# Moving the scaling of a float32 residual from ScalarE to VectorE in a two-layer decoder trunk

**Profiler page.** The page is one execution under the profiler, slowest core; times in us unless marked ns, Lnnn a source line. Parts: engine busy times, 40 slices in busy tenths (PEclk is TensorE's granted clock), DMA queues, the critical chain, the costliest instruction groups (busy, mean ns, idle before and its releaser), DMA issues.

```text
span 2583.4 us, 39454 instructions
## 1 busy us (share of the span) xinstructions
PE 2462.0 (95%) x16054; PEld 2344.8 (91%) x16054; DVE 915.0 (35%) x2028; ACT 627.0 (24%) x1352; POOL 504.9 (20%) x254
## 2 busy tenths in 40 slices
PE   6999998999999999998999798898999999999996
PEld 6988997999999999998998455798999999999995
DVE  3455534222322322327135445434322322322325
ACT  1223305121121022023101556505121121122122
POOL 2111214221211211213220000114221211211210
PEclk9999999999999999999999899999999999999998
DMA  5200412232232232222111956402232232232221
GB/s 161 72 22 32 119 33 66 74 122 65 81 113 70 84 105 76 92 92 82 54 58 59 274 191 250 143 33 66 78 118 70 80 109 76 87 97 81 87 76 70
DMA packets 77253, 240.12 MB, mean 93 GB/s; under 512 B 25168, under 2 KB 42192, under 8 KB 69328
## 3 DMA queue, kind: packets, MB, share of 16 engines
q1 hardware_dynamic: 60464, 167.65, 19.4%
q10 hardware_dynamic: 16688, 71.05, 9.5%
HBM read 224.78 MB, written 81.71 MB: 119 GB/s over the span
## 4 chain that ended last, share of the span: by engine, by line
PE 80%; issue 7%; DVE 6%; ACT 3%; POOL 2%; DMA 1%; SPq 1%; POOLq 0%; DVEq 0%; ACTq 0%
PE PS L1193 70%; POOL WS L458 2%; PE PS L1222 1%; PE PS L1471 1%; PE PS L1457 1%; DVE ZN L820 1%; PE PS L1483 1%; PE PS L1496 1%; PE PS L1522 1%; PE PS L1271 1%; PE PS L1238 1%; DMA KC<-in_kt 1%; DVE XS L785 1%; ACT X L539 1%; DMA WR<-in_w 1%
## 5 line engine op out<-in xcount | busy, mean ns | idle before, releaser
L1193 PE MATMUL PS<-XS,WS 128*128 128x384 f32 (+1 forms) x8208 | 1382.9, 328 | 33.8 <-DVE XS L785 19.5
L1193 PEld LDWEIGHTS PS<-XS,WS 128*128 128x128 f32 x8208 | 1355.5, 189 | 48.5 <-issue 36.1
L458 POOL TENSOR_TENSOR WS<-WR,WS 128x1024 fp32r<-128x1024 f32 x178 | 436.1, 2450 | 1900.2 <-DVE WS L798 1059.9
L1193 PE MATMUL PS<-HID,WS 128*128 128x384 f32 (+1 forms) x4608 | 765.4, 326 | 2.2 <-DVE X L995 2.1
L1193 PEld LDWEIGHTS PS<-HID,WS 128*128 128x128 f32 x4608 | 758.3, 188 | 4.6 <-DVE X L995 4.3
L621 ACT ACTIVATE RT<-PS 128x384 f32<-128x384 f32 (+1 forms) x192 | 91.0, 474 | 1113.3 <-PE PS L1193 1113.3
L976 DVE TENSOR_TENSOR HID<-ST,HID 128x384 fp32r<-128x384 f32 (+1 forms) x192 | 105.8, 551 | 632.2 <-ACT HID L627 632.2
L995 DVE TENSOR_TENSOR X<-X,PS 128x384 f32<-128x384 f32 (+1 forms) x336 | 177.5, 531 | 401.3 <-PE PS L1193 401.1
L625 ACT ACTIVATE ST<-RT 128x384 f32<-128x384 f32 (+1 forms) x192 | 97.5, 508 | 7.8
L627 ACT ACTIVATE HID<-ST 128x384 fp32r<-128x384 f32 (+1 forms) x192 | 97.5, 508 | 6.1
L471 POOL TENSOR_TENSOR XS<-X,XS 128x384 fp32r<-128x384 f32 (+1 forms) x72 | 69.0, 967 | 91.7 <-ACT XS L543 88.1
(11 more groups left out here) (166 smaller groups left out, 1220.4 us busy)
## 6 DMA issues: line engine op xcount, KB each, us to landing
WR<-in_w SPq DMA_DIRECT2D x178, 512.0 KB, 3.3
out_d_ks<-in_cache_d_k ACTq DMA_DIRECT2D x96, 340.0 KB
out_d_vs<-in_cache_d_v ACTq DMA_DIRECT2D x96, 340.0 KB
KC<-in_kt SPq DMA_DIRECT2D x16, 1024.0 KB, 9.7
VCD<-in_cache_d_v SPq DMA_DIRECT2D x16, 1024.0 KB, 7.2
TH<-in_th SPq DMA_DIRECT2D x4, 1024.0 KB, 8.2
KC<-in_kt SPq DMA_DIRECT2D x8, 512.0 KB, 6.5
VCD<-in_cache_d_v SPq DMA_DIRECT2D x32, 128.0 KB, 7.4
```

Source lines behind the costliest of these rows:

```text
L458: pool.tensor_tensor(WS[:, slot, 1, :], WR[:, raw, :], WS[:, slot, 0, :].bitcast(F32), ALU.subtract).then_inc(w_split, 1)
L1193: last = pe.matmul(out[:, 0:gw], WS[:, slot, a, (off + k) * P:(off + k + 1) * P], src[:, b, k, c0:c0 + gw], start=(n == 0), stop=(n == 3 * ...
```

**Timings so far.**

| what | value |
|---|---|
| median of 3 runs | 2587.49 us (2585.44 to 2594.78) |
| the profiled execution | 2585.44 us, its span in the trace 2583.4 us |
| granted TensorE clock, mean | 0.984 of full speed |

**Reference program.**

```python
def layer_norm(x, g, b):
    xf = x.astype(jnp.float32)
    mu = jnp.mean(xf, axis=-1, keepdims=True)
    var = jnp.mean(jnp.square(xf - mu), axis=-1, keepdims=True)
    return ((xf - mu) * lax.rsqrt(var + LN_EPS) * g.astype(jnp.float32) + b.astype(jnp.float32)).astype(x.dtype)

def squared_relu_mlp(x, w1, w2):
    return jnp.square(jax.nn.relu(x @ w1)) @ w2

# in trunk(), for each layer
        # even_mixer and odd_mixer end in:  mix = concatenate([...]) @ w_out + b_out
        x = layer_norm(DEEPNORM_ALPHA * x + mix, ln1_g[layer], ln1_b[layer])
        x = layer_norm(DEEPNORM_ALPHA * x + squared_relu_mlp(x, mlp_w1[layer], mlp_w2[layer]),
                       ln2_g[layer], ln2_b[layer])
```

**Change tried.** The alpha scaling and the mixer's bias leave ScalarE. In layer 0 VectorE scales four chunks of one group at a time, in place, ahead of the additions of the output projection. After each of the first three layer norms VectorE scales every chunk of X by alpha in place, once GpSimd has written its low part; the spilled X is thus already scaled. The bias is added in the same instruction that adds the product. The scaling instruction stands ahead of the "F" part of its quarter. The first step of the down projection is no longer written out by itself in VectorE's program, and the low split of the last group of the mixer's output now stands before the first addition of the output projection.

```diff
--- before.py
+++ after.py
@@ -209,7 +209,7 @@
         w_hi, w_split = sem("w_hi"), sem("w_split")
         p_mm, p_evac = sem("p_mm"), sem("p_evac")
         h_mm, h_evac, h_sq, hid_hi, hid_ready = sem("h_mm"), sem("h_evac"), sem("h_sq"), sem("hid_hi"), sem("hid_ready")
-        x_hi, x_split, res_ready = sem("x_hi"), sem("x_split"), sem("res_ready")
+        x_hi, x_split, x_scaled = sem("x_hi"), sem("x_split"), sem("x_scaled")
         ft_mm, ve_ready, std_ready, zn_ready = sem("ft_mm"), sem("ve_ready"), sem("std_ready"), sem("zn_ready")
         bt_mm, b_evac, b_hi, b_evac_odd = sem("bt_mm"), sem("b_evac"), sem("b_hi"), sem("b_evac_odd")
         dve_link, vt_mm, vt_evac = sem("dve_link"), sem("vt_mm"), sem("vt_evac")
@@ -357,7 +357,7 @@
                 weight(t)
 
             for g, (c0, gw) in enumerate(GROUP):
-                sp.wait_ge(b_evac, 24 + 8 * (g + 1))
+                sp.wait_ge(x_scaled, 24 + 8 * (g + 1))
                 sp.dma_start(io["spill"][:, :, c0:c0 + gw], X[:, :, c0:c0 + gw]).then_inc(spilled, 16)
             for t in range(T_OIN + 6, T_OIN + ODD_IN):
                 weight(t)
@@ -641,18 +641,7 @@
                 act.dma_start(dst.rearrange("a (k f) -> (a k) f", k=16),
                               src.rearrange("a (k f) -> (a k) f", k=16)).then_inc(copied, 16)
 
-            def residual(l, s):
-
-                for g, (c0, gw) in enumerate(GROUP):
-                    act.wait_ge(xr_in[g] if l else x0_in[s][g], 16)
-                    for j in range(4):
-                        m = 4 * s + j
-                        act.activation(X[:, m, c0:c0 + gw], X[:, m, c0:c0 + gw], ACT.Identity, scale=ALPHA,
-                                       bias=col((C_OBOUT if l else C_EBOUT) + m)).then_inc(res_ready, 1)
-
             def mlp(l, name, out):
-                residual(l, 0)
-                residual(l, 1)
                 for g in range(3):
                     for j in range(4):
                         ln_weave(2 * l, g, j)
@@ -798,6 +787,14 @@
                 dve.tensor_copy(WS[:, t % NSLOT, 0, :], WR[:, t % NRAW, :]).then_inc(w_hi, 1)
 
             def ln_weave(l, phase, quarter, parts="BF"):
+                if "B" in parts and 0 <= phase - 2 <= 2 and quarter > 0 and l < 3:
+                    g = phase - 2
+                    c0, gw = GROUP[g]
+                    for k in BACK_CHUNKS[quarter - 1]:
+
+                        dve.wait_ge(x_split, XS_LN[l] + 8 * g + k + 1)
+                        dve.tensor_scalar(X[:, k, c0:c0 + gw], X[:, k, c0:c0 + gw], ALPHA, None, ALU.mult)\
+                           .then_inc(x_scaled, 1)
                 if "F" in parts and 0 <= phase - 1 <= 2 and quarter > 0:
                     g, tt = phase - 1, quarter - 1
                     n = 9 * l + 3 * g + tt
@@ -949,6 +946,7 @@
                     a_slot(u - 12)
                     if g:
                         split_low(1, Y, (g - 1,), (j,))
+            split_low(1, Y, (2,))
 
             def out_super(l, s):
 
@@ -957,12 +955,16 @@
                     for j in range(4):
                         u = base + 12 * s + 4 * g + j
                         m = 4 * s + j
-                        dve.wait_ge(res_ready, 24 * l + 12 * s + 4 * g + j + 1)
+                        if l == 0 and j == 0:
+                            dve.wait_ge(x0_in[s][g], 16)
+                            half = X[:, 4 * s:4 * s + 4, c0:c0 + gw]
+                            link(dve.tensor_scalar(half, half, ALPHA, None, ALU.mult))
+                        if l == 1 and s == 0 and j == 0:
+                            dve.wait_ge(xr_in[g], 16)
                         dve.wait_ge(p_mm, u + 1)
-                        dve.tensor_tensor(X[:, m, c0:c0 + gw], X[:, m, c0:c0 + gw], taken(u)[:, 0:gw],
-                                          ALU.add).then_inc(p_evac, 1)
-                        if l == 0 and s == 0 and g == 0 and j < 2:
-                            split_low(1, Y, (2,), (j,))
+                        bias = col((C_EBOUT if l == 0 else C_OBOUT) + m)
+                        dve.scalar_tensor_tensor(out=X[:, m, c0:c0 + gw], in0=taken(u)[:, 0:gw], scalar=bias,
+                                                 in1=X[:, m, c0:c0 + gw], op0=ALU.add, op1=ALU.add).then_inc(p_evac, 1)
                         if g == 2:
                             w_high((T_EOUT if l == 0 else T_OOUT) + m + NSLOT)
                         if s == 1:
@@ -983,17 +985,13 @@
                         if weave is not None and g < 2:
                             ln_weave(weave, 3 + g, j)
 
-            def down_super(l, i, weave, first=False):
+            def down_super(l, i, weave):
                 for g, (c0, gw) in enumerate(GROUP):
                     for m in range(8):
                         v = 8 * g + m
                         dve.wait_ge(p_mm, 24 * i + (U_MLP[l] + v + 1))
-                        if first:
-                            dve.scalar_tensor_tensor(out=X[:, m, c0:c0 + gw], in0=X[:, m, c0:c0 + gw], scalar=ALPHA,
-                                                     in1=taken(v)[:, 0:gw], op0=ALU.mult, op1=ALU.add).then_inc(p_evac, 1)
-                        else:
-                            dve.tensor_tensor(X[:, m, c0:c0 + gw], X[:, m, c0:c0 + gw], taken(v)[:, 0:gw],
-                                              ALU.add).then_inc(p_evac, 1)
+                        dve.tensor_tensor(X[:, m, c0:c0 + gw], X[:, m, c0:c0 + gw], taken(v)[:, 0:gw],
+                                          ALU.add).then_inc(p_evac, 1)
                         if g == 2 and m % 2 == 1:
                             if weave is None:
                                 w_high_loop(i, T_MLP[l] + m // 2 + 2 * NSLOT)
@@ -1004,10 +1002,8 @@
 
             def mlp(l):
                 hidden_low(l, 0, 2 * l)
-                dve.wait_ge(x_split, XS_LN[2 * l] + 24)
-                down_super(l, 0, None, True)
-                hidden_low(l, 1, None)
-                with dve.Fori(1, N_HB - 1) as i:
+                dve.wait_ge(x_scaled, 48 * l + 24)
+                with dve.Fori(0, N_HB - 1) as i:
                     down_super(l, i, None)
                     hidden_low(l, i + 1, None)
                 down_super(l, N_HB - 1, 2 * l + 1)
```

**After the run.** Slower: a run takes 1.4% more time than it did.

| | before | changed |
|---|---|---|
| median of 5 runs | 2588.27 us | 2625.28 us |
| range | 2585.44 to 2594.78 us | 2620.89 to 2629.95 us |
| span of the profiled execution | 2583.4 us | 2628.5 us |
| granted TensorE clock, mean of that execution | 0.984 | 0.975 |

The ratio is 1.0137 with a 95% interval of 1.0117 to 1.0155: the changed kernel is slower by about 36 us. The single profiled executions lie 45 us apart, so the trace shows somewhat more than the medians do.

What follows compares the result with a forecast made beforehand. TensorE bounds the kernel (busy 95%), but VectorE bounds the layer-norm stretches. Norms 11.8 us plus 2.7 us at layer 0's output projection sum to 14.5 us, ScalarE gaining nothing: 2601 us, range 2593 to 2609.

Steps and rivals of the forecast that it cites:

- 11.8 us for the three norms: Layer norms followed by scalings: VectorE's added work delays TensorE about 3.7 us per even norm and 4.4 us in the odd one.
- 2.7 us for the start of layer 0's output projection: Third unit there must wait 2.7 us, as two low splits and a large scaling now precede the first evacuation.
- What bounds the kernel where the change acts: Layer-norm stretches: VectorE runs without a gap and TensorE waits for it, 0.81 and 1.26 us for ZN in an even norm.
- priced phase 3 like phase 2: Layer norms: phases 2 and 3 both exposed, 2.1 us per phase from the full quarters 2 and 3.
- Nothing is gained on ScalarE: ScalarE: the 48 instructions removed were ones nobody on TensorE's path waited for, so no gain there.
- The price of one scaling: VectorE: about 0.42 us for 384 elements, from a row with 280 ns for 128 and 487 ns for 512; 30 us in all.
- The 2.1 us forecast for phase 2 of a norm: Quarter 1's idle VectorE absorbs most; full quarters 2 and 3, at 1.26 us (three chunks) and 0.84 us (two), cost 2.1 us.
- The prediction's rival: Norms: TensorE's existing waits for GpSimd's low parts absorb VectorE's lag; about 1 us per norm, near 2592 us; "same" had 0.47.

**Why the prediction was wrong: the direction was right, the scaling was mis-sized where it mattered.**

The prediction was 2601 us with a range of 2593 to 2609 us, and the kernel takes 2625.28 us, a ratio of 1.0137 (1.0117 to 1.0155), about 36 us slower. The forecast added up 11.8 us for the three norms after which X is scaled and 2.7 us for the start of layer 0's output projection. In the profiled executions, which lie 45 us apart, these norms added 8.0, 9.5 and 5.9 us, 23.4 us in all; 9.7 us came before the first of them (1.9 of these ahead of anything that the change touches), and another 12.3 us behind the norms. These are differences of offsets: an offset is how much later the same VectorE instruction starts than in the kernel before.

**The main cause.** Most of the loss lies in and just behind the three layer norms after which X is scaled. In their phase 2 a float32 scaling on VectorE stands right behind the weight cast that releases GpSimd's 2.4 us instruction, and is held until that instruction ends. Such a scaling takes up to 2.57 us, where undisturbed ones take 0.30 us each (0.89 us for three in a row); the eight of the first norm's phase take 4.75 + 3.83 + 2.81 = 11.4 us. VectorE has no slack there, so the statistics and ZN come later and TensorE waits. With the scalings moved ahead of the cast, and nothing else changed, the ratio fell from 1.0137 to 1.0077. With the scalings left in place but in a form that also writes the sum of its output, which is slower by itself and is never held (474 to 555 ns), it fell to 1.0084. By the Trainium skill, SBUF — State Buffer, section "Who interferes with whom", VectorE in a two-port mode and GpSimd take a shared port pair for a whole instruction, and the form of `tensor_scalar` that also writes its accumulator stays out of these modes. The traces agree, with 316 to 2569 ns for the one form and 474 to 555 ns for the other.

**What bounds the kernel where the change acts.** The prediction said that the norms' stretches have VectorE without a gap and TensorE waiting for it, although VectorE is 35% busy over the span. This held for phase 2, where the three norms added 7.8, 7.3 and 7.0 us. With only the part of the change that lies in layer 0's output projection, and so without the scalings behind the norms, the first norm was as fast as before: an offset of 6.9 us ahead of it and 7.0 us behind it. The prediction priced phase 3 like phase 2, and that did not hold. Phase 3 changed the offset by 0.2, 2.2 and -1.1 us; no weight is cast there, and in the first norm three scalings take 0.89 us.

**Nothing is gained on ScalarE.** The prediction said that the 48 instructions taken from it were on no path of TensorE's. Nothing in the traces speaks against it; it was not tried by itself.

**The price of one scaling: the step that failed.** It was taken as 0.42 us from a scaling of the same kind in the attention, 30 us for all 72. The 72 took 47.1 us, though the undisturbed price was even lower (0.30 us, and 24 us for all 72 once most were out of GpSimd's way). A price for an instruction was read in a place where GpSimd is nearly idle (0 to 1 tenths busy in those slices), and used in one where it is started by the very instruction in front. The 2.1 us forecast for phase 2 of a norm became 7 to 8 us. With the scalings ahead of the cast it was 1.4, 1.3 and 1.5 us, so the arithmetic on slack was near once the hold was gone.

**The wait at the entry of layer 0's output projection.** The prediction had TensorE wait 2.7 us for the first addition, behind two low splits of 1.48 us and a scaling. It waited 4.81 us. The first of these splits met GpSimd's weight instruction and took 3.66 us. This could have been read before: in the trace of the kernel before, one of the two same splits stands as

```profile
305.16 3.86 POOL L458 TENSOR_TENSOR WS<-WR,WS 128x1024 fp32r<-128x1024 f32 x1 [0.63 <-DVE WS L793]
...
307.13 3.23 DVE L785 TENSOR_TENSOR XS<-Y,XS 128x1280 fp32r<-128x1280 f32 x1
```

beside a GpSimd instruction from 305.16 to 309.02, and the prediction took the row of the other one, 1.48 us. With this part of the change alone the kernel was slower by a ratio of 1.0028, 7.2 us. The Trainium skill, SBUF — State Buffer, section "Who interferes with whom", has an instruction of VectorE with two SBUF inputs contend with a GpSimd instruction that reads SBUF, and the 3.23 us agree.

**The clock: left out of the sum.** The prediction priced the waits and not what comes after them. Behind its longer waits TensorE ran single units at a granted clock of 0.59 to 0.63, 6.7 to 7.1 us each where three of the four had taken 4.2 to 4.5 us at 1.00. Of the 45 us between the two traces 25.7 us are idle time of TensorE, and in the other 19.4 us the same matmuls took longer. From the mean clock one gets 2628.5 x 0.025 = 66 us against 2583.4 x 0.016 = 41 us, about 24 us (an upper reading, as it also counts idle time, and the third digit of the clock is worth 2.6 us). The cause was tested at one place, the third unit of layer 0's output projection. With matmuls that nobody reads filling the wait of 4.8 us, the unit behind it ran at 1.00 and took 4.4 us. In the four traces with the same wait unfilled it took 5.9 to 7.15 us. The Trainium skill, TensorE: Matmul & The Clock Gate, section "HAM oscillation — how this bites in real kernels", describes units that start at the low level after waits; the trace agrees here, with 0.59 behind the unfilled wait in the changed kernel.

**The way in which it might have been harmless.** The prediction's rival had the lag absorbed in TensorE's waits for GpSimd's low parts, 1 us per norm and 2592 us in all. Even with the scalings ahead of the cast, phases 2 and 3 added 2.9, 3.5 and 1.5 us in the three norms, and in the changed kernel the hold made them far larger. This rival is out.

**What stays open.** With the scalings ahead of the cast, and the last low split of layer 0's output projection back behind its first two additions, the kernel is still slower by a ratio of 1.0054 (1.0031 to 1.0077), 14 us. Its one trace is 19.9 us longer than that of before: 11.3 us of this are idle time of TensorE, and in 8.6 us the same matmuls took longer. Its offset grows by 1.3 to 1.4 us in each phase 2, and by 5.7, 4.4 and 2.6 us between the end of one norm's phase 3 and the next norm. Just behind each of these norms TensorE ran 6.8 us at a clock of 0.50; at full clock that is 3.4 us less each time, an estimate from the clock alone. Which added instructions cause the waits, and why the clock falls there behind short ones, was not tried. Nor were the smaller parts of the change (the bias in the addition, the wait of the first down projection for all scalings) tried by themselves outside layer 0's output projection.

**What to carry to other kernels.**

Price an added instruction from a row in the same surroundings, and look at what the neighbouring engine does at that moment. A fast float32 scaling on VectorE that stands behind the instruction that starts GpSimd costs the rest of GpSimd's instruction, here 2.6 instead of 0.3 us. Move it ahead of that trigger, or give it a slower form that is not held; each gave back 0.5 to 0.6%. Where TensorE is the limit, a wait added to it costs more than its length, since the unit behind may run at the low clock: 4.8 us of waiting cost 6.3 to 7.5 us.

**What the runs showed of the hardware that was not expected.**

- A slower form of the same operation made the kernel faster: 0.54 us for each scaling instead of a median of 0.35 us, and 13.7 us less in all, because none of them was held by GpSimd.
- The length of a single wait does not tell whether the clock falls. In the changed kernel the unit at 458.87 us ran at 0.59 behind a wait of 1.82 us and 2.3 us of transposes; in the kernel before the unit at 407.30 us ran at 1.00 behind a wait of 2.11 us, and the same kind of unit in layer 1, at 1760.57 us, at 0.72 behind a wait of 2.11 us as well. Why the three differ was not tried.
- A fast scaling of 1536 columns took 0.95 us undisturbed and 3.14 us beside GpSimd's instruction. That GpSimd instruction took 3.8 us where its like in the norms took 2.4 us, and a tensor-by-tensor subtraction of VectorE, 1.75 us long, ran beside it first. So either engine seems to be the one that waits; which of the two was first was not varied by itself.
